# Smaller expert items, a shared tail and a paced GpSimd in two gather stages

### Which function is being tuned?

```python
def peer_ffn(h, wq, k1, k2, u_tab, v_tab):
    def block(xb):                                   # 128 tokens
        q = (xb @ wq).reshape(PEER_BLOCK, PEER_HEADS, 2, PEER_HALF)
        s1 = jnp.einsum('phd,kd->phk', q[:, :, 0], k1).astype(jnp.float32)
        s2 = jnp.einsum('phd,kd->phk', q[:, :, 1], k2).astype(jnp.float32)
        v1, i1 = lax.top_k(s1, PEER_TOPK)
        v2, i2 = lax.top_k(s2, PEER_TOPK)
        cand = (v1[..., :, None] + v2[..., None, :]).reshape(PEER_BLOCK, PEER_HEADS, PEER_TOPK * PEER_TOPK)
        cand_id = (i1[..., :, None] * N_KEYS + i2[..., None, :]).reshape(PEER_BLOCK, PEER_HEADS, PEER_TOPK * PEER_TOPK)
        top_s, top_pos = lax.top_k(cand, PEER_TOPK)
        eid = jnp.take_along_axis(cand_id, top_pos, axis=-1)
        g = jax.nn.softmax(top_s, axis=-1)
        act = jax.nn.gelu(jnp.einsum('pd,phkd->phk', xb, u_tab[eid]))
        return jnp.einsum('phk,phkd->pd', g.astype(xb.dtype) * act, v_tab[eid])
    return lax.map(block, hb).reshape(B, S, D)
```

### What does the change do?

The items become ten: the first and the last item of a stage are cut in two, so that the list of heads is 1, 1, 2, 2, 2 for the first half of the tokens and 2, 2, 2, 1, 1 for the second. The first projection is done in two halves, with scores and their copies behind each. Exponentials of an item two ahead are computed after the first 16 diagonals of an item instead of after all. In the last 40 slots every third (13 in all) is no longer summed by TensorE: VectorE adds gate times row in SBUF, and the last residual adds the two sums. Gathers of v start 8 slots past the end of their item instead of 4 pairs. Behind each pair of gathers GpSimd writes 256 columns of zeros into scratch and drains; the space comes from two of the 14 diagonals.

```diff
 PAIR = 2
 URING = 10
 VRING = 10
-NDIAG = 14
-VLAG = 4
+NDIAG = 12
+VLAG = 8
...
+            work = [(0, 0, 1), (0, 1, 1), (0, 2, 2), (0, 4, 2), (0, 6, 2),
+                    (1, 0, 2), (1, 2, 2), (1, 4, 2), (1, 6, 1), (1, 7, 1)]
+            start, item_of = [], []
+            for p, (b, h, heads) in enumerate(work):
+                start.append(len(item_of))
+                item_of += [p] * (TOPK * heads)
+            slots = len(item_of)
+
+            def column(n):
+                p = item_of[n]
+                return TOPK * work[p][1] + n - start[p]
+
+            def columns(p):
+                return slice(TOPK * work[p][1], TOPK * (work[p][1] + work[p][2]))
+
+            tail = [n for n in range(slots - TAIL, slots) if n % 3 == 2]
+            summed = [n for n in range(slots) if n not in tail]
...
+                rest = QT[:, 1].rearrange("p t n -> p (t n)")
                 spare = self.xn[:].rearrange("p b d -> p (b d)")
                 dots, wts = spare[:, 0:P], spare[:, P:2 * P]
-                diag = spare[:, 2 * P:].rearrange("p (d n) -> p d n", n=P)
+                pace = spare[:, 2 * P:4 * P]
+                diag = spare[:, 4 * P:].rearrange("p (d n) -> p d n", n=P)
                 shift = self.mod[:, 3 * KT:4 * KT]
                 parts = HEADS // PAIR
-                work = [(b, q) for b in range(NB) for q in range(parts)]
-                slots = len(work) * PICKS
                 H = [self.PS[:, 6:8, :].rearrange("p h n -> p (h n)"), self.PS[:, 4:6, :].rearrange("p h n -> p (h n)")]
...
+                def collected(b, h):
+
+                    return b + 1 + (2 * h if h < 2 else 2 * (h // 2) + 2)
...
-                    for j in range(parts):
+                    wq = [self.take(pe).rearrange("p (k n) -> p k n", k=4) for _ in range(2)]
+                    for e in range(2):
+                        for k in range(KT):
+                            for t in range(2):
+                                c = (2 * e + t) * P
+                                ins = nc.tensor.matmul(self.PS[:, e, t * SEQ:(t + 1) * SEQ], wq[k // 4][:, k % 4, c:c + P],
+                                                       self.hT[:, k, :], start=(k == 0 and t == 0), stop=(k == KT - 1),
+                                                       skip_group_check=True)
+                        if e == 0:
+                            ins.then_inc(S.half, 1)
+                            back(0)
+                            pe.wait_ge(S.keysT_out, 1)
+                        else:
+                            ins.then_inc(self.w_used, 2)
+                        pe.wait_ge(S.queries, e + 1)
+                        scores(0, 2 * e, 2 * e + 2)
+                    for j in range(1, parts):
                         self.project(pe, S, [("F", 512)], self.hT, KT, first=j)
-                        if j == 0:
-                            back(0)
-                        scores(j)
-                    pe.wait_ge(S.score_out, 2 * parts)
+                        pe.wait_ge(S.queries, j + 2)
+                        pe.wait_ge(S.score_out, 2 * j + 2)
+                        scores(j, 0, LISTS)
+                    pe.wait_ge(S.score_out, 2 * parts + 2)
                     back(1)
 
                     pe.wait_ge(S.p_free0, 4)
...
-                        first, last = n % (slots // NB) == 0, n % (slots // NB) == slots // NB - 1
-                        if n % 2 == 0:
-                            pe.wait_ge(S.diag, n // 2 + 1)
+                    for r, n in enumerate(summed):
+                        b, m = work[item_of[n]][0], l * slots + n
+                        if r % 2 == 0:
+                            pe.wait_ge(S.diag, r // 2 + 1)
                         pe.wait_ge(*slot_landed(self.v_landed, VRING, m))
                         for h in range(2):
-                            ins = nc.tensor.matmul(self.PS[:, 2 * b + h, :], diag[:, n % NDIAG, :],
+                            ins = nc.tensor.matmul(self.PS[:, 2 * b + h, :], diag[:, r % NDIAG, :],
                                                    rowsV[:, m % VRING, h * BANK:(h + 1) * BANK],
-                                                   start=first, stop=last, skip_group_check=True)
-                        if n % 2 == 1:
+                                                   start=(n % (slots // NB) == 0),
+                                                   stop=(n == slots // NB - 1 or n == summed[-1]), skip_group_check=True)
+                        if r % 2 == 1 or r == len(summed) - 1:
                             ins.then_inc(self.v_used, 1)
 
...
-                    def queries(j):
+                    def queries(j, e):
+                        nc.scalar.copy(QT[:, j % 2, 2 * e:2 * e + 2, :].rearrange("p t n -> p (t n)"),
+                                       self.bank(j, e)).then_inc(self.freed(S, j), 1)
+
+                    def collect(j, first, last, count):
+                        for b in range(NB):
+                            act.wait_ge(S.scores, count + b + 1)
+                            nc.scalar.copy(SC[:, b, LISTS * j + first:LISTS * j + last].rearrange("p i n -> p (i n)"),
+                                           self.PS[:, 4 + b, first * P:last * P]).then_inc(S.score_out, 1)
+
+                    act.wait_ge(S.half, 1)
+                    queries(0, 0)
+                    nc.scalar.drain().then_inc(S.queries, 1)
+                    collect(0, 0, 2, 0)
+                    self.leave(act, 0)
+                    queries(0, 1)
+                    nc.scalar.drain().then_inc(S.queries, 1)
+                    collect(0, 2, 4, 2)
+                    exponentials(act, S, 0)
+                    for j in range(1, parts):
                         self.leave(act, j)
                         if j >= 2:
-                            act.wait_ge(S.scores, 2 * (j - 1))
+                            act.wait_ge(S.scores, 2 * j)
                         for e in range(2):
-                            nc.scalar.copy(QT[:, j % 2, 2 * e:2 * e + 2, :].rearrange("p t n -> p (t n)"),
-                                           self.bank(j, e)).then_inc(self.freed(S, j), 1)
+                            queries(j, e)
                         nc.scalar.drain().then_inc(S.queries, 1)
...
+                        if j == 2:
+                            exponentials(act, S, 1)
+                    for p, (b, h, heads) in enumerate(work):
+                        c = columns(p)
                         act.wait_ge(S.dots, p + 1)
                         nc.scalar.activation(wts[:, c], dots[:, c], ACT.Gelu_apprx_tanh).then_inc(S.gelu, 1)
                         act.wait_ge(S.weights, p + 1)
-                        for i in range(PICKS):
-                            n, e = p * PICKS + i, expert(p, i)
-                            if n >= NDIAG and n % 2 == 0:
-                                act.wait_ge(self.v_used, (l * slots + n + 2 - NDIAG) // 2)
-                            ins = nc.scalar.activation(diag[:, n % NDIAG, :], self.ident, ACT.Copy, scale=wts[:, e:e + 1])
-                            if n % 2 == 1:
-                                ins.then_inc(S.diag, 1)
-                        if p + 2 < len(work):
-                            exponentials(act, S, *work[p + 2], p + 3)
+                        for n in range(start[p], start[p] + TOPK * heads):
+                            if n not in tail:
+                                r = summed.index(n)
+                                if r >= NDIAG and r % 2 == 0:
+                                    act.wait_ge(self.v_used, used + (r + 2 - NDIAG) // 2)
+                                ins = nc.scalar.activation(diag[:, r % NDIAG, :], self.ident, ACT.Copy,
+                                                           scale=wts[:, column(n):column(n) + 1])
+                                if r % 2 == 1 or r == len(summed) - 1:
+                                    ins.then_inc(S.diag, 1)
+                            if n == start[p] + TOPK - 1 and p + 2 < len(work):
+                                exponentials(act, S, p + 2)
 
...
-                                gates(ve, S, b, q, p + 1)
-                            next(ahead, None)
+                            if i == size - 4:
+                                gates(ve, S, p)
+                            for _ in range(3 - heads):
+                                next(ahead, None)
                         nc.vector.drain().then_inc(S.dots, 1)
...
                     def residual(b):
 
-                        ve.wait_ge(self.v_used, (l * slots + (b + 1) * slots // NB) // 2)
-                        nc.vector.tensor_tensor(acc.rearrange("p (h n) -> p h n", h=2), self.PS[:, 2 * b:2 * b + 2, :],
-                                                self.gate[:, 1, :].rearrange("p (h n) -> p h n", h=2), ALU.mult)
+                        sums = self.PS[:, 2 * b:2 * b + 2, :]
+                        pair = acc.rearrange("p (h n) -> p h n", h=2)
```

(209 more changed lines are left out.)

3 lines of the change are left out of this document (removed).

### What does the profiler show before the change?

One profiled execution on the slowest core, in us unless ns is written; L12 is line 12 of the kernel. 1 busy time (PEld: TensorE's weight loads), 2 busy tenths in 40 slices (PEclk: granted clock), 3 DMA queues, 4 the chain that ended last, 5 costly groups with the idle time before them and its releaser, 6 DMA issues. The chain is left out here.

```text
span 4007.0 us, 33907 instructions
## 1 busy us (share of the span) xinstructions
PE 3353.4 (84%) x12104; PEld 2207.5 (55%) x12104; DVE 1994.1 (50%) x3582; ACT 926.5 (23%) x1563; POOL 1023.9 (26%) x1090
## 2 busy tenths in 40 slices
PE   5894777778985777779997899999998989999798
PEld 3662222224653222223786687876687878654387
DVE  5468666641538666651644455534455435302354
ACT  0201111111111111111432344412343412101143
POOL 0016777763006777774000000000000001100000
PEclk9797999999888999999999999999999989999899
DMA  9369999997629999997452354542455533243353
GB/s 363 132 224 393 409 409 409 409 409 259 232 88 385 409 409 409 409 409 291 155 187 76 132 187 166 187 152 84 137 189 173 188 119 114 95 163 110 126 179 115
DMA packets 402035, 951.13 MB, mean 237 GB/s; under 512 B 30652, under 2 KB 171488, under 8 KB 401632
## 3 DMA queue, kind: packets, MB, share of 16 engines
q0 software_dynamic: 147456, 536.94, 34.1%
q1 hardware_dynamic: 245088, 397.09, 28.8%
q10 hardware_dynamic: 9344, 15.22, 1.1%
HBM read 948.06 MB, written 1.07 MB: 237 GB/s over the span
## 5 line engine op out<-in xcount | busy, mean ns | idle before, releaser
L1362 PE MATMUL PS<-v_rows,xn 128*128 128x512 f32 x2048 | 946.5, 609 | 385.1 <-DMA v_rows<-in_peer_v_dram,peer_ids 385.1
L1362 PEld LDWEIGHTS PS<-v_rows,xn 128*128 128x128 f32 x2048 | 377.9, 193 | 952.5 <-issue 566.4
L1423 DVE CUSTOM_DVE_ANT_0 u_rows<-u_rows,PS 128x1024 f32<-128x1024 f32 x512 | 623.1, 1221 | 411.8 <-DMA u_rows<-in_peer_u_dram,peer_ids 387.1
L701 DVE TENSOR_TENSOR ring_lo<-ring,ring_hi 128x2048 fp32r<-128x2048 f32 x198 | 452.9, 2292 | 260.2 <-ACT ring_hi L640 259.7
L1477 POOL DMA_INDIRECT u_rows<-in_peer_u_dram,peer_ids x512 | 484.3, 946 | 266.7 <-issue 148.9
L1477 POOL DMA_INDIRECT v_rows<-in_peer_v_dram,peer_ids x512 | 482.1, 942 | 221.6 <-issue 130.6
L439 PE MATMUL PS<-hT,ring 128*128 128x256 f32 x2048 | 448.1, 380 | 4.8 <-DVE hT L405 2.1
L640 ACT CAST ring_hi<-ring 128x2048 fp32r<-128x2048 f32 x198 | 376.7, 1912 | 283.3 <-PE PS L557 156.2
L557 PE MATMUL PS<-ring_hi,hT_hi 128*128 128x512 f32 x1056 | 421.7, 399 | 16.4 <-DVE hT_lo L741 12.1
L439 PEld LDWEIGHTS PS<-hT,ring 128*128 128x128 f32 x2048 | 388.9, 191 | 61.4 <-issue 4.7
L557 PE MATMUL PS<-ring_hi,hT_lo 128*128 128x512 f32 x1056 | 415.6, 394 | 0.0
(11 more groups left out here) (360 smaller groups left out, 2786.6 us busy)
## 6 DMA issues: line engine op xcount, KB each, us to landing
ring<-in_ffn_w_gate_dram SPq DMA_DIRECT2D x132, 512.0 KB, 3.7
ring<-in_ffn_w_up_dram SPq DMA_DIRECT2D x132, 512.0 KB, 4.7
ring<-in_ffn_w_down_dram SPq DMA_DIRECT2D x66, 1024.0 KB, 4.8
ring<-in_w_in_dram SPq DMA_DIRECT2D x64, 1024.0 KB, 4.9
ada_ring<-in_ada_w_dram SPq DMA_DIRECT2D x96, 512.0 KB, 8.0
ring<-in_peer_wq_dram SPq DMA_DIRECT2D x16, 1024.0 KB, 5.0
ring<-in_c_w_in_dram SPq DMA_DIRECT2D x14, 1024.0 KB, 4.9
ring<-in_w_out_dram SPq DMA_DIRECT2D x8, 1024.0 KB, 11.3
```

Source lines behind the costliest of these rows:

```text
L701: nc.vector.tensor_tensor(halves(c)[1], slot, halves(c)[0], ALU.subtract).then_inc(S.w_lo, 1)
L1362: ins = nc.tensor.matmul(self.PS[:, 2 * b + h, :], diag[:, n % NDIAG, :], rowsV[:, m % VRING, h * BANK:(h + 1) * BANK], start=first, stop= ...
L1423: ins = nc.vector.tensor_tensor_reduce(rowsU[:, m % URING, :], rowsU[:, m % URING, :], H[b], 1.0, 0.0, ALU.mult, ALU.add, dots[:, e:e + 1])
```

### What were the times without the change?

| what | value |
|---|---|
| median of 3 runs | 4009.05 us (3993.26 to 4012.06) |
| profiled execution | 4009.0 us, span 4007.0 us |
| busy: PE, DVE, ACT, POOL | 84%, 50%, 23%, 26% of the span |
| gathers (q0, software): packets, MB | 147456, 536.94 |
| steady GB/s in both expert stages | 409 (slices 5 to 9 and 14 to 18 of 40) |
| POOL gathers of u, of v | 512 each, 946 and 942 ns |
| PE sums of v, 2048 records | 946.5 us busy, 385.1 us waiting for rows of v |
| DVE products of u, 512 | 623.1 us busy, 387.1 us waiting for rows of u |

### Faster or slower?

Change in run time: +57.8%.

The kernel after takes 6323.34 us (median of 10 runs), before 4008.0 us: ratio 1.578, 95% interval 1.5765 to 1.5803. It is 58% slower; the forecast was 2% slower.

The account below looks back on a forecast made before the run. DMA bounded the kernel before, with GpSimd close behind; write and drain would make GpSimd the bound, 737 us per stage against 702. That adds 70 us over both stages: 4009 + 70, about 4080 us, range 3940 to 4190.

Parts of the forecast that it names:

- 0.15 us to spare: Steady part of an expert stage: four gathers take GpSimd 4.97 of 5.12 us, so only 0.15 us is waiting.
- The sum: GpSimd per expert stage: 256 x (2.48 + 0.4) = 737 us, start terms cancelling at 13 us, against 702: 35 us more.
- The term that was mis-sized: Behind each gather pair on GpSimd: write and drain together 0.4 us, estimated between 98 and 859 ns; 0.08 us spare.
- The strongest way to the other side: Write and drain hide between gathers, costing 0.1 us: GpSimd needs 660 us, kernel ends near 3940 us; chance of faster 0.31.
- The gains: Both expert stages: earlier gathers, shorter tail and steadier start give 35 us per stage, 70 us in all.
- the earlier start: Start of each expert stage: a smaller first item lets the gathers start about 13 us earlier.
- The tail: Last 40 rows of a stage: running at DMA's pace takes 51 us instead of some 69, about 18 us gained.

### Why was the prediction wrong?

The prediction said slower, and by a mechanism that exists: GpSimd has only 0.15 us to spare in 5.12 us per four gathers, so anything added behind each pair makes it the bound. With the write alone that is what happened: a pair took 2.68 us instead of 2.56, and the program 4025.34 us, under 1% more than before. The sum failed at one other term, the drain, and it is the drain that made the kernel 58% slower. In its loss GpSimd is not short of time, as the prediction had it; it stands and waits. So the direction came out, but little of it through the step that was reckoned.

- **Main cause.** A drain on GpSimd behind gathers does not end when GpSimd has issued them, but when their rows have landed. With a drain behind every two gathers only one pair is ever in flight: 7.3 us per pair instead of 2.56, 145 GB/s instead of 409, 1876 us per expert stage instead of 703. With the drain and without the write the kernel took 6310.07 us, with the write and without the drain 4025.34 us, with neither 3978.92 us; the changed kernel took 6323.34 us. With an explicit wait for the landing in place of both it took 6282.76 us, nearly the same loss without any drain. Whether it is the landing itself that ends the drain, or something within 0.1 us of it, these runs do not tell (the next gather came 0.84 us behind the landing with the drain, 0.75 us with the plain wait).
- **The term that was mis-sized.** Write and drain together were put at 0.4 us, between the rows for a write of one column (98 ns) and an operation of 128 columns (859 ns). Both rows are of instructions with no gathers ahead of them. The write fits that sum: 0.33 us, of which 0.20 us show in the pair. The drain takes the rest of 7.3 us, some 4.8 us of pause. Where GpSimd had first waited for the landing, the pause around the drain was 0.94 us instead of 4.8 us: its length is set by the landing. There the next gather came 1.34 us behind VectorE's use of the row, against 0.72 us with the plain wait and neither instruction; so write and drain together cost 0.6 us when nothing is under way, and the 0.4 us were not far from that. What they left out was the wait. The prediction's sum had no row of a drain behind a gather, and treated an instruction that waits as one that works.
- **What could have been seen before.** Before the change the two rings of 10 rows let ten gathers or so be under way, and it took a median 14.8 us and at least 4.4 us from issue to landing. DMA kept its 409 GB/s because issue did not wait for that. The question "what does a drain wait for" put against the 4.4 us would have given over 4 us per pair as a rival to 0.4 us. The Trainium skill says, in "Perfetto Trace Analysis", section "DMA Instruction — SWDGE (GPSIMD)", that the recorded end of such a DMA is the end of generating its descriptors and not of moving its data. The trace agrees that the rows land later: 0.94 us recorded, 4.9 us to landing in the median. The Trainium skill says, in "PSUM — Partial Sum Buffer", section "Engine vs sequencer instructions", that a drain "waits for the engine to go fully idle". Whether rows still on their way count as work of GpSimd it leaves open; here the next gather followed their landing by 0.84 us.
- **The strongest way to the other side** was that write and drain hide in the 0.30 us between gathers. The write partly did: of its 0.33 us, 0.13 us went into the pause, which fell to 0.17 us. The drain could not.
- **The gains** were put at 35 us per stage. Without write and drain the kernel was 0.75% faster, 30 us by the ratio. Nearly all of that is the earlier start: the first gather came 17 us earlier in the first stage (258.01 us, 275.32 before), and 8 us sooner behind the end of the first stage in the second (212.3 us, 220.8 before); the forecast was 13 us each. The length of the stages, from the first gather to the addition to X, hardly changed: 702.5 us against 703.1 and 700.5 against 703.2. The tail gained, as forecast: from VectorE's last product to its first reading of TensorE's sums it took some 58 us instead of 72. But VectorE stood idle for 21.5 us before the end, until ScalarE had run a gelu, and GpSimd waited 7 us each for new expert numbers at 287 and 333 us, and that may have taken the gain back. No run here isolates those two waits.
- **The clock** fell with the rows, not the other way round: between 400 and 600 us the mean granted clock was 0.97 before (nearly always at 2.4 GHz), 0.65 in the changed kernel (more often at 1.2 GHz), where TensorE was busy for 37% of the time, and 0.94 without write and drain. TensorE's records got longer, 905 instead of 609 ns, but it still waited 2213.7 us for rows of v, so the clock is an effect here and not what set the time.

### What carries over to other kernels?

Ask of every wait-like instruction what it waits for, and price it by that, not by its neighbours of the same engine. A drain on the engine that issues gathers turns a deep queue into a queue of one pair; if a transfer's landing takes several times its share of DMA's time, several must be under way to keep DMA busy. Here four or five gave 389 GB/s, and one pair at a time 145. Where an order between GpSimd's own writes is needed, a semaphore on the earlier write gives it without holding up the gathers (here 4025 us instead of 6323).

### What did the runs show of the hardware?

- With a drain behind each pair of gathers the next gather started 0.84 us behind the landing of the pair's second gather (0.84 to 0.91 us in nine pairs of ten), through pauses of 4.5 to 5.1 us. The profile calls the whole pause "issue".
- Issued one pair at a time, gathers of 512 KB landed 4.2 us (the first of a pair) and 5.2 us (the second) after their start and gave 145 GB/s. With four or five under way (an estimate from 5.9 us to landing and 2.68 us per pair) they gave 389 GB/s, with ten or so 409.
- With the landing awaited first, write and drain together put off the next gather by 0.6 us; the write took half of that.
- A write of 128x256 float32 on GpSimd took 0.33 us, and behind it the pause before a gather fell from 0.30 to 0.17 us.
